# One more pipeline stage in the norm prologue, two more in the output stage

### Which function is being tuned?

```python
h_lat = _rmsnorm(x, norm_g[i]) * (1.0 + scale) + shift
h_ctx = _rmsnorm(ctx, norm_g[i]) * (1.0 + scale_c) + shift_c
...
y_lat, y_ctx = _mixer(h_lat, h_ctx, w_in[i], na_rpb[i], lg_f, lg_b, ret_norm_g[i],
                      w_out[i], update_ctx)
x = x + gate * y_lat
...
return _rmsnorm(x, final_norm_g)
```

### What does the change do?

In the prologue the shift is cut off from the scale as a part of its own (`A_s2b`), one step later, and the parts of a step are issued from the oldest tile to the youngest. In the output stage the residual add moves one step behind the gate products and is halved between GpSimd and VectorE; mean and power get a step of their own, and the final scale and the store follow one step behind those. `r32s` has four buffers for two, and the two halves of one are tracked apart. The order of issue is final scale, add and sum of squares, gate, mean and power.

```diff
@@ prologue
+                def A_s2b(t):
+                    t32, t32B = t32s[t % 2], buf("t32A%d" % (t % 2))
+                    hb, hbB = hbs[t % 2], buf("hbA%d" % (t % 2))
+                    At, Sh, nm = (A_t, sh_t, "t") if t < 16 else (A_c, sh_c, "c")
                     tk.op(P_, lambda e: e.tensor_tensor(out=hb[:, 0:512], in0=t32[:, 0:512], in1=Sh[:, 0:512], op=ALU.add),
...
-                for step in range(NT + 3):
+                for step in range(NT + 4):
                     if step < NT:
                         A_s0(step)
+                    if 0 <= step - 4 < NT:
+                        A_s3(step - 4)
+                    if 0 <= step - 3 < NT:
+                        A_s2b(step - 3)
+                    if 0 <= step - 2 < NT:
+                        A_s2(step - 2)
                     if 0 <= step - 1 < NT:
                         A_s1(step - 1)
-                    if 0 <= step - 2 < NT:
-                        A_s2(step - 2)
-                    if 0 <= step - 3 < NT:
-                        A_s3(step - 3)
@@ output stage
-                r32s = [sbt(sD, "r32_%d" % i, [128, D], F32) for i in range(2)]
+                r32s = [sbt(sD, "r32_%d" % i, [128, D], F32) for i in range(4)]
...
+                def D_s1a(t):
+                    r, rB, rhB = rbuf(t)
                     for half in range(2):
                         a, aB = pbank[(t % 2) * 2 + half]
...
-                              reads=[aB, buf("gate_t")], writes=[rB])
-                    tk.op(P_, lambda e: e.tensor_tensor(out=r[:, :], in0=r[:, :], in1=xsb[:, :], op=ALU.add),
+                              reads=[aB, buf("gate_t")], writes=[rB if half == 0 else rhB])
+
+                def D_s1b(t):
...
+                    tk.op(P_, lambda e: e.tensor_tensor(out=r[:, 0:512], in0=r[:, 0:512], in1=xsb[:, 0:512], op=ALU.add),
                           reads=[rB, xB], writes=[rB])
+                    tk.op(V, lambda e: e.tensor_tensor(out=r[:, 512:1024], in0=r[:, 512:1024], in1=xsb[:, 512:1024], op=ALU.add),
+                          reads=[rhB, xB], writes=[rhB])
                     tk.op(S_, lambda e: e.activation(out=junk2[:, :], in_=r[:, :], func=AF.Square, accum_out=ssD[:, c, 0:1]),
...
+                def D_s2a(t):
                     c = t % 4
...
                     tk.op(P_, lambda e: e.tensor_tensor(out=ssD[:, c, 2:3], in0=ssD[:, c, 1:2], in1=cneg[:, 0:1], op=ALU.pow),
                           reads=[sB_, buf("cneg")], writes=[sB_])
+
+                def D_s2b(t):
...
                     tk.op(V, lambda e: e.scalar_tensor_tensor(out=o_s[:, :], in0=r[:, :], scalar=ssD[:, c, 2:3],
                                                               in1=fng_t[:, :], op0=ALU.mult, op1=ALU.mult),
...
-                for step in range(16 + 2):
+                for step in range(16 + 4):
                     if step < 16:
                         D_s0(step)
+                    if 0 <= step - 4 < 16:
+                        D_s2b(step - 4)
+                    if 0 <= step - 2 < 16:
+                        D_s1b(step - 2)
                     if 0 <= step - 1 < 16:
-                        D_s1(step - 1)
-                    if 0 <= step - 2 < 16:
-                        D_s2(step - 2)
+                        D_s1a(step - 1)
+                    if 0 <= step - 3 < 16:
+                        D_s2a(step - 3)
```

More of the change, by code:

```diff
@@ L1174, in D_s0, with rbuf @@
                                 reads=yT_all + [buf("wo")] + hT_all[0:16], writes=[aB], inc=(k == 7))
[L1176 to L1179, removed]
+                NR = 4
+                def rbuf(t):
+                    return r32s[t % NR], buf("r32_%d" % (t % NR)), buf("r32h_%d" % (t % NR))
+                def D_s1a(t):
+                    r, rB, rhB = rbuf(t)
                     for half in range(2):
@@ L1184, in D_s1 @@
                                                                            op=ALU.mult),
-                              reads=[aB, buf("gate_t")], writes=[rB])
-                    tk.op(P_, lambda e: e.tensor_tensor(out=r[:, :], in0=r[:, :], in1=xsb[:, :], op=ALU.add),
+                              reads=[aB, buf("gate_t")], writes=[rB if half == 0 else rhB])
+                def D_s1b(t):
+                    xsb, xB = xs3[t % 3], buf("xsD%d" % (t % 3))
+                    r, rB, rhB = rbuf(t)
+                    c = t % 4
+                    tk.op(P_, lambda e: e.tensor_tensor(out=r[:, 0:512], in0=r[:, 0:512], in1=xsb[:, 0:512], op=ALU.add),
                           reads=[rB, xB], writes=[rB])
+                    tk.op(V, lambda e: e.tensor_tensor(out=r[:, 512:1024], in0=r[:, 512:1024], in1=xsb[:, 512:1024], op=ALU.add),
+                          reads=[rhB, xB], writes=[rhB])
                     tk.op(S_, lambda e: e.activation(out=junk2[:, :], in_=r[:, :], func=AF.Square, accum_out=ssD[:, c, 0:1]),
-                          reads=[rB], writes=[buf("junkD"), buf("ssD%d" % c)])
-                def D_s2(t):
-                    r, rB = r32s[t % 2], buf("r32_%d" % (t % 2))
+                          reads=[rB, rhB], writes=[buf("junkD"), buf("ssD%d" % c)])
+                def D_s2a(t):
                     c = t % 4
@@ L1199, in D_s2 @@
                           reads=[sB_, buf("cneg")], writes=[sB_])
+                def D_s2b(t):
+                    r, rB, rhB = rbuf(t)
+                    c = t % 4
+                    sB_ = buf("ssD%d" % c)
                     o_s, o_sB = ost[t % 2], buf("ost%d" % (t % 2))
@@ L1202, in D_s2 @@
                                                               in1=fng_t[:, :], op0=ALU.mult, op1=ALU.mult),
-                          reads=[rB, sB_, buf("fng_t")], writes=[o_sB])
+                          reads=[rB, rhB, sB_, buf("fng_t")], writes=[o_sB])
                     tk.dma(Y_, out_d[b, t * 128:(t + 1) * 128, :], o_s[:, :], reads=[o_sB])
-                for step in range(16 + 2):
+                for step in range(16 + 4):
                     if step < 16:
                         D_s0(step)
+                    if 0 <= step - 4 < 16:
+                        D_s2b(step - 4)
+                    if 0 <= step - 2 < 16:
+                        D_s1b(step - 2)
                     if 0 <= step - 1 < 16:
-                        D_s1(step - 1)
-                    if 0 <= step - 2 < 16:
-                        D_s2(step - 2)
+                        D_s1a(step - 1)
+                    if 0 <= step - 3 < 16:
+                        D_s2a(step - 3)
             barrier()
```

### What did one profiled run look like?

How to read it: one execution, slowest core, us unless ns; L and a number is a source line. 1 busy time by engine, 2 the same in 40 slices (tenths; PEclk the granted TensorE clock), 3 DMA queues, 4 the chain that set the end, 5 groups by cost and what they waited for, 6 DMA issues and landing times.

```text
span 1982.0 us, 29361 instructions; the slowest of 8 cores (1966.1 to 1982.0 us)
## 1 busy us (share of the span) xinstructions
PE 1260.0 (64%) x6384; PEld 567.2 (29%) x6384; DVE 920.1 (46%) x2654; ACT 744.4 (38%) x2235; POOL 599.1 (30%) x873
## 2 busy tenths in 40 slices
PE   1221599999945737565750289999985563755574
PEld 0110244433312314233320234343332232323331
DVE  0056136666623536355343514666662253635544
ACT  0055135555511434255112514565541153425421
POOL 1175410000012436255343830000002243625454
PEclk8555789888567859775885589898757775976597
DMA  7943230100022020202555313100002202020344
GB/s 112 145 160 100 33 33 6 12 1 1 1 43 22 1 22 1 22 1 65 169 171 170 117 19 31 17 1 1 1 1 43 22 1 22 1 22 2 97 169 160
DMA packets 97257, 100.09 MB, mean 51 GB/s; under 512 B 64248, under 2 KB 78912, under 8 KB 96960
## 3 DMA queue, kind: packets, MB, share of 16 engines
q1 hardware_dynamic: 24288, 75.14, 11.7%
q0 software_dynamic: 72800, 23.07, 11.2%
HBM read 104.46 MB, written 16.81 MB: 61 GB/s over the span
## 4 chain that ended last, share of the span: by engine, by line
PE 43%; DMA 13%; DVE 13%; issue 11%; POOL 9%; ACT 8%; SPq 1%; DVEq 1%; ACTq 0%; POOLq 0%
PE ps_b L551 10%; PE ps_b L563 9%; PE ps_b L740 8%; DMA sb_wbuf<-w_in 7%; PE ps_b L706 7%; POOL sb_r L1186 3%; DMA sb_bada<-b_ada 2%; DVE sb_ost L1201 2%; PE ps_b L758 2%; DVE sb_yt L1040 1%; POOL sb_hbA L498 1%; DMA sb_xsA<-x 1%; ACT sb_junkR L1026 1%; POOL sb_vaug L581 1%; ACT sb_junkA L480 1%
## 5 line engine op out<-in xcount | busy, mean ns | idle before, releaser
L551 PE MATMUL ps_b<-sb_wbuf,sb_hT 128*128 128x512 bf16 (+1 forms) x1440 | 347.0, 395 | 242.3 <-DMA sb_wbuf<-w_in 166.1
L145 POOL DMA_DIRECT2D sb_wbuf<-w_in x58 | 51.4, 886 | 755.5 <-DVE sb_yT L766 408.0
L551 PEld LDWEIGHTS ps_b<-sb_wbuf,sb_hT 128*128 128x128 bf16 x1440 | 141.8, 104 | 419.5 <-issue 296.3
L740 PE MATMUL ps_b<-sb_PT,sb_vaug 128*65 128x64 bf16 (+3 forms) x960 | 206.5, 305 | 13.2 <-DVE sb_PT L719 10.6
L714 ACT ACTIVATE sb_eS<-ps_b 128x512 bf16<-128x512 f32 (+2 forms) x352 | 169.8, 507 | 106.9 <-PE ps_b L706 96.4
L706 PE MATMUL ps_b<-sb_qT,sb_kT 64*128 64x64 bf16 (+1 forms) x960 | 195.9, 298 | 0.0
L563 PE MATMUL ps_b<-sb_hT,sb_wbuf 128*128 128x512 bf16 (+1 forms) x832 | 195.2, 382 | 0.3
L719 DVE TENSOR_TENSOR sb_PT<-sb_eS,sb_Mint 128x256 bf16<-128x256 bf16 (+1 forms) x576 | 113.0, 248 | 117.5 <-ACT sb_eS L714 83.0
L1171 PE MATMUL ps_b<-sb_hT,sb_yT 128*128 128x512 bf16 x512 | 131.4, 419 | 44.5 <-DVE sb_r L1182 42.7
L508 PE MATMUL ps_b<-sb_ident,sb_hbA 128*128 128x128 bf16 x288 | 36.4, 306 | 160.1 <-POOL sb_hbA L498 141.3
L751 DVE RECIPROCAL sb_rd<-sb_rdr 65x256 f32<-65x256 f32 x64 | 111.9, 1749 | 34.0 <-ACT sb_rdr L750 33.8
(11 more groups left out here) (120 smaller groups left out, 2242.1 us busy)
## 6 DMA issues: line engine op xcount, KB each, us to landing
sb_xsA<-x SPq DMA_DIRECT2D x32, 512.0 KB, 3.4
sb_xsD<-x SPq DMA_DIRECT2D x32, 512.0 KB, 4.4
out<-sb_ost SPq DMA_DIRECT2D x32, 512.0 KB, 2.9
sb_wbuf<-w_in POOLq DMA_DIRECT2D x56, 256.0 KB, 4.5
sb_wst<-w_out SPq DMA_DIRECT2D x16, 512.0 KB, 3.9
sb_wb<-w_ada POOLq DMA_DIRECT2D x12, 512.0 KB, 6.8
sb_wbuf<-w_in POOLq DMA_DIRECT2D x2, 1024.0 KB, 18.6
sb_xsA<-ctx SPq DMA_DIRECT2D x4, 512.0 KB, 3.5
```

The source lines that it names most:

```text
L145: e.dma_start(out=it[1], in_=it[2], **it[4]).then_inc(it[3], 16)
L551: tk.op(T_, lambda e, k=k, a=a: e.matmul(a[:, 0:ncol], lhsT=hT[:, k, t * 128:(t + 1) * 128], rhs=wb[:, k, c0:c0 + ncol], start=(k == 0), s ...
L740: tk.op(T_, lambda e, tile=tile, imm=imm, o_dst=o_dst, vcols=vcols, pos=pos, nq=nq: e.matmul(o_dst, lhsT=vaug[:, tile, p, vcols], rhs=p_f[ ...
```

### How long did it take before?

| what | us |
|---|---|
| median of 2 runs | 1996.24 |
| lowest and highest | 1984.06, 2008.41 |
| profiled execution, its own time | 1983.62 |
| its span, slowest core (4) | 1982.0 |
| busy PE, DVE, ACT, POOL in the span | 1260.0, 920.1, 744.4, 599.1 |
| mean granted TensorE clock of core 4 | 0.742 of full speed |

### Did it help?

New time over old: 0.978, so faster.

The kernel after the change takes 1944.03 us (median of 11 runs, 1940.06 to 1954.43) for 1984.49 us (median of 10 runs of the kernel before, 1980.73 to 2021.43). The ratio is 0.978, 95% interval 0.975 to 0.982. (The ratio and its interval compare undisturbed runs alone; the two medians, over all runs, give 0.980.) The kernel is faster, but the interval reaches across 0.98, so whether the gain is over 2% is not settled. The profiled execution took 1944.63 us, its slowest core, 5, a span of 1942.9 us.

What follows compares the result with a forecast made beforehand. The prediction took cross-engine wait chains behind barriers, not one engine, as the bound where the change acts. Output stages save 38 us and the prologue 6: 1996 - 44, about 1952; predicted 1950 us, range 1920 to 1984.

Steps and rivals of the forecast that it cites:

- a chain across engines that ends behind a barrier: Output stage: no single engine bounds it, so time off each tile comes off the end; 19 us a batch, 38 for two.
- the 1996 us that the forecast started from: Whole kernel: the time before the change from which the forecast took off 44 us, giving about 1952 us.
- The forecast gain of 44 us: Whole kernel: 38 us from the output stages of two batches plus 6 in all from the prologue.
- the add comes off the ring: Output stage: half the residual add on VectorE, half on GpSimd (1.17 us) beside it, takes the 2.33 us add off the wait chain.
- the tile at 4.7 us: Output stage: summed time of one tile after the change, for 6.10 before; sixteen tiles save 16 x 1.4 = 22 us.
- the 1.15 us allowed for gaps, power and signals: Output tile: 0.3 us of gaps, plus about 0.55 for the mean's power and 0.3 of signalling before the next scale.
- a longer fill and drain: Output stage: 3 us a batch lost to the extra steps, taken off the 22 us saved, leaving 19.
- The prologue, forecast at 6 us: Prologue: some 0.35 us a tile, 6 us a batch, less 3 for one extra step; 6 in all.
- taking the shift away from the scale frees the power and shortens the tile: Prologue: dropping the scale before the half add, with which the power stretches to 1.21 from 0.55 us, saves some 0.35 a tile.
- the ring over TensorE and ScalarE: Prologue: a ring over two steps (power, half add, transposes, eviction, Square) that the new order keeps.
- The way not to gain: GpSimd and VectorE stretch each other; output tile stays 5.5 us, prologue gains nothing, about 1982 us; within 2% given 0.39.

### Why was the prediction right, and where it was not?

The main cause of the measured gain is the output stage: there a tile (128 tokens) fell from 6.10 to 4.87 us, mostly because GpSimd's serial residual add of 2.33 us became a half of 1.26 us. With the output stage's change alone the two output stages were 36.7 us shorter, all but 1.1 us of what the stages of the whole change gave back (37.8). Halving the add at the old pipeline depth gave 32.8 us in these stages, the extra pipeline steps with the whole add on GpSimd 23.4, both together 36.7: on top of the depth the halving is worth 13.3 us, on top of the halving the depth 3.9, and most of what either brings alone is the same time. The times of the whole kernels give the same order, with fewer us: 26.4 less with the halving, 21.0 with the depth, 37.7 with both. Both single edits also track the two halves of a buffer apart, which shortens the gate products from 1.49 to 1.28 us a tile and is a part of either gain.

- **Where the time lies.** The forecast read the output stage as a chain across engines that ends behind a barrier, so that every microsecond off its tile comes off the end. That was right: it put 38 us there, and 36.8 were measured. The time, 1944 us, lies within 6 us of the 1950 forecast; part of that is luck, since the 1996 us that the forecast started from, the median of two runs, were 12 us above the 1984.49 of ten. The forecast gain of 44 us is to be compared with 40.5.
- **The step that failed: the add comes off the ring,** the chain of waits that sets the time of a tile. It did not. GpSimd's half add starts 0.21 us ahead of VectorE's final scale and holds it up until it ends: the scale is recorded with 2.14 us instead of 1.28. With the new depth but the whole add on GpSimd, the scale was recorded with 3.22 us, so the full 2.35 us add was still on the ring. With all adds on VectorE it was 1.28 again. Where the scale and GpSimd's add met, they did not run beside each other; the one that came second waited.
- **Why the sum still came out near.** The forecast put the tile at 4.7 us. The scale's hold-up of 0.86 us was missing from it. Against that, the two gate products took 1.28 us for the 1.49 of the kernel before, and the 1.15 us allowed for gaps, power and signals came out at 0.63 (4.87 less 2.14 + 0.68 + 1.28 + 0.14; VectorE's records overlap by 0.08 us each where gaps had been allowed for). So a tile gave back 1.23 us and not 1.4, an error of 2.7 us a batch element. The 3 us a batch element put down for a longer fill and drain erred the other way: 16 times 1.23 us is 19.7, and 17.9 and 18.9 were measured, so they cost 0.8 to 1.8, in part because the last two scales, with no add beside them, took 1.28 us. The error in the mechanism and the errors in the sizes nearly cancelled; the right total does not confirm the mechanism.
- **The prologue, forecast at 6 us, gave 1.0.** The step that failed was that taking the shift away from the scale frees the power and shortens the tile. The power did fall, from 1.57 to 1.06 us, but the scale grew from 1.28 to 2.21 us, since now GpSimd's half shift starts first. The ring became power, scale, mean, power within one step, 3.59 us a tile for 3.54. From its first scale to its last each prologue became 0.3 to 0.5 us longer; what was gained came ahead of the first scale, which the forecast did not name. With both shift halves on VectorE the prologues were 15.7 us shorter in all, at 3.19 us a step, so the ring over TensorE and ScalarE that the forecast named was not the limit.
- **The way not to gain, that VectorE and GpSimd stretch each other,** was named, and it is what happened. It took back in the prologue what the shorter power gave, and cost 0.86 us on each output tile's scale, but it did not cost the gain of the halving, because the half add is still 1.1 us shorter than the whole one.

The Trainium skill, page "SBUF — State Buffer", section "SBUF: two separate sides", states the rule: between a VectorE instruction with two SBUF inputs and a GpSimd instruction that reads SBUF, whichever starts first gets the ports that they share for the whole instruction, and the other "fully blocks". The traces agree: 3.22 us for a 1.28 us scale that started 0.20 us into a 2.35 us add. The Trainium skill says on the same page, section "Who interferes with whom", that a VectorE instruction with at most one SBUF input, outside the 2-port performance modes, does not contend; the trace agrees, with gate products, from PSUM and SBUF, at 0.68 us each also where the second of them overlapped a GpSimd add.

The medians differ by 40.5 us, the stages above by 37.8; the interval of the ratio, 0.975 to 0.982, spans 36 to 50 us and holds both. Averaged over the eight cores of the two profiled executions, the spans differ by 38.1 us, of which 36.9 lie in the output stages and prologues. With the add halved at the old depth, stages that the edit does not touch were 7.0 us longer on that average, so a few microseconds between whole kernels are not to be read as the work of an edit.

What stays open: with the whole add left on GpSimd, the extra depth, the new order of issue and the finer tracking together take 0.75 us off a tile. The finer tracking accounts for some 0.2 of it, as the shorter gate products at the old depth show; how the other 0.54 divides between the order and the extra steps was not measured.

### What carries over to other kernels?

When work is moved to GpSimd so that it runs beside VectorE, first look at what VectorE reads then: where it reads two SBUF tensors, count the two durations one behind the other instead of taking the longer one (here a 1.28 us scale beside a 2.35 us add took 3.22), and ask which of the two starts first. An instruction that is recorded longer than elsewhere on the same shape, with its engine "busy", may be waiting: compare its time with the same shape where the other engine is idle. Deeper pipelining and a shorter serial operation can save the same microseconds, so measure each alone before crediting either.

### What did the runs show of the hardware?

- GpSimd's 128x1 power, 0.55 us by itself, took 1.06 us when it started beside a 0.69 us VectorE add and 1.5 to 1.6 us beside a VectorE instruction of 1.23 to 1.28 us: even a one-column operation waits for the VectorE instruction to end. An exception: the second power of either prologue of the kernel before started 0.05 us after a scale and took 0.55 us, and the scale 1.31, so for starts this close the traces do not settle whether and which of the two waits.
- The final scale, when held up, ends about 1.1 us after GpSimd's add where it takes 1.28 alone (1.09 in the kernel after, 1.07 behind the whole add), so some 0.2 us of its own time are not added to the wait.
- A 1024-column f32 add took 2.33 us on GpSimd and 1.22 us on VectorE. Where the two engines take turns, moving half of an add from VectorE to GpSimd made the output tile longer, 4.87 us for 4.58 on average.
